# Order of the sections and casting of layer two's weights in a two-layer decoder trunk

### Which function is being tuned?

```python
for i in range(DEPTH):                       # DEPTH = 2, D_MODEL = 1024
    h = rmsnorm(x, norm_pre_g[i])
    if i % N_MIXERS == 0:                    # retention, 8 heads
        branch, xq, gate = retention_branch(h @ ret_w_in[j], positions)
        w_out = ret_w_out[j]
    else:                                    # u * sigmoid(g), conv, layernorm, silu
        branch, xq, gate = conv_branch(h @ conv_w_in[j], conv_dw_w[j], ...)
        w_out = conv_w_out[j]
    xa = memory_attention(xq, mem_k, mem_v)
    y = jnp.concatenate([branch, xa], axis=-1) * jax.nn.silu(gate)
    x = x + rmsnorm(y @ w_out, norm_post_g[i])
```

### What was edited?

The new function order puts three sections of layer one first; after them the layers alternate, and three sections of layer two come last: (0,0), (0,1), (0,2), (1,0), (0,3), (1,1), ..., (0,7), (1,5), (1,6), (1,7). Fifteen weights of layer two, which is all of them, are written by GpSimd's transfers; none is staged. Eleven casts are started at retention steps 17 to 47 (sections (0,1) and (0,2)), four in the first section of layer two. The other lines keep waits and bank choices in keeping with the new order.

```diff
--- before.py
+++ after.py
@@ -28,6 +28,8 @@
 SCALE = 128.0 ** -0.5
 GROW = 2080
 NWS = 3
+LEAD = 3
+CAST_STEPS = (17, 20, 23, 26, 29, 32, 35, 38, 41, 44, 47)
 LN_TILES = (3, 5, 7, 8, 9, 10, 11, 13, 15)
 OUT_ROWS = (12, 13, 14, 15, 0, 1, 2, 3, 4, 5, 6, 7, 8, 9, 10, 11)
 
@@ -73,13 +75,21 @@
     return c, [float(x) for x in cdec]
 
 
+def order(ng):
+
+    lead = min(LEAD, ng)
+    secs = [(0, k) for k in range(lead)]
+    for k in range(ng):
+        secs.append((1, k))
+        if k + lead < ng:
+            secs.append((0, k + lead))
+    return secs
+
+
 def walk(ng, e):
 
 
-    secs = [(0, 0)]
-    for k in range(1, ng):
-        secs += [(0, k), (1, k - 1)]
-    secs.append((1, ng - 1))
+    secs = order(ng)
     e.begin()
     norm_rows(e, 0, 0)
     e.first_cast(1)
@@ -647,10 +657,8 @@
         walk(ng, names)
         wnum = {w: i for i, w in enumerate(names.weights)}
         xnum = {w: i for i, w in enumerate(names.rows)}
-        secs = [(0, 0)]
-        for k in range(1, ng):
-            secs += [(0, k), (1, k - 1)]
-        secs.append((1, ng - 1))
+        secs = order(ng)
+        ahead = {s: secs[i - 1] if i else None for i, s in enumerate(secs)}
         hbuf = {s: i % 2 for i, s in enumerate(secs)}
         hbuf[2, 0] = 1
 
@@ -663,7 +671,7 @@
             src = w_src(w)
             if src in s_cast or src in [w_src(x) for x in staged]:
                 continue
-            if src[:2] == ("out", 1) or src[:2] == ("fm", 1) and src[2] > 0 or src[0] == "ug" and src[1] > 1:
+            if src[:2] in (("out", 1), ("fm", 1)) or src[0] == "ug":
                 s_cast[src] = sem("cast_" + "_".join(str(x) for x in src))
             else:
                 staged.append(w)
@@ -848,7 +856,7 @@
 
                     def norm_turn(self, L, k, c):
                         t.wait_ge(s_hb, N.at("hb", (L, k, c)))
-                        b = 7 if (L, k) in ((1, ng), (2, 0)) or L == 0 and k != 1 else tile_bank()
+                        b = 7 if (L, k) in ((0, 0), (2, 0)) or L == 0 and ahead[L, k][0] == 1 else tile_bank()
                         fill(("tr", L, k, c), b)
                         turned(b, hb[c % 2], 8).then_inc(s_full[b], 1)
 
@@ -1130,8 +1138,8 @@
                         v.wait_ge(*full(("qk", k, hp, c)))
                         if hp == 0 and c == 0:
                             v.wait_ge(s_sin, N.at("sin", (k, 2)))
-                            if k >= 2:
-                                v.wait_ge(*full(("cv", k - 2, 11)))
+                            if k >= LEAD:
+                                v.wait_ge(*full(("cv", k - LEAD, 11)))
                         if len(rotated) >= 2:
                             v.wait_ge(s_qk, N.at("qk", rotated[-2]))
                         rotated.append((k, hp, c))
@@ -1406,8 +1414,7 @@
                     def conv(self, k, cb):
                         b = 3 + cb % 2
                         if cb % 2 == 0 and cb < 8:
-                            before = (0, k + 1) if k + 1 < ng else (1, k - 1)
-                            a.wait_ge(s_res, N.at("res", before + (cb // 2,)))
+                            a.wait_ge(s_res, N.at("res", ahead[1, k] + (cb // 2,)))
                         a.wait_ge(*full(("cv", k, cb)))
                         a.activation(out=convT[:, cb, :], in_=bank(b), func=AF.Identity, bias=dwb[:, cb:cb + 1]
                                      ).then_inc(s_conv, 1)
@@ -1576,8 +1583,6 @@
 
                     def gate_in(self, k, cb):
                         cast_quarters(p, 1, ("ug", k, cb // 2), cb % 2 * 2 + 1, 4)
-                        if k == 0 and cb in (1, 3):
-                            cast()
 
                     def out_half(self, L, k, nb, h):
                         cast_quarters(p, 1, ("out", L, k, nb, h), 0, 1)
@@ -1603,7 +1608,7 @@
                         p.wait_ge(s_nm, N.at("nm", ("p", r)))
                         p.tensor_tensor(out=r_nb[i], in0=r_nm[i], in1=r_rs[i], op=ALU.mult).then_inc(s_rs, 1)
                         N.up("rs", r)
-                        if r in (17, 20, 22, 25, 27, 30):
+                        if r in CAST_STEPS:
                             cast()
 
                     def ln_sum(self, k, cb):
@@ -1796,8 +1801,8 @@
                             q.wait_ge(s_zst, 16 * nseq)
                             q.wait_ge(s_cws, 16 * 12)
                         q.wait_ge(s_gst[cb % 3], 16 * (n // 3 + 1))
-                        if cb == 0 and k + 1 < ng:
-                            q.wait_ge(s_qk, N.at("qk", (k + 1, 3, 3)))
+                        if cb == 0 and ahead[1, k][0] == 0:
+                            q.wait_ge(s_qk, N.at("qk", (ahead[1, k][1], 3, 3)))
                         if n >= 3:
                             q.wait_ge(*full(("cv", (n - 3) // 12, (n - 3) % 12)))
                         for o in range(4):
```

### What did one profiled run look like?

How to read it: one execution, slowest core, us unless ns; L and a number is a source line. 1 busy time by engine, 2 the same in 40 slices (tenths; PEclk the granted TensorE clock), 3 DMA queues, 4 the chain that set the end, 5 groups by cost and what they waited for, 6 DMA issues and landing times.

```text
span 2770.1 us, 49266 instructions; the slowest of 8 cores (2738.9 to 2770.1 us)
## 1 busy us (share of the span) xinstructions
PE 2328.0 (84%) x14864; PEld 1125.7 (41%) x14864; DVE 1217.2 (44%) x2962; ACT 1293.8 (47%) x2663; POOL 482.0 (17%) x845
## 2 busy tenths in 40 slices
PE   3678775679998988989888998989988999988885
PEld 1244342334443445434444445434453445433332
DVE  4254351316543267235563257335563256333424
ACT  2365371334554437254463446345463446444442
POOL 2243241001320024001230014001230013100000
PEclk9899897989999999999999999999999999999998
DMA  7985899984447544665437644665537644675753
GB/s 213 281 278 195 250 180 202 203 213 144 163 151 233 177 160 165 194 198 174 156 134 248 199 149 150 214 201 166 181 119 249 197 141 160 197 210 178 224 167 108
DMA packets 205085, 520.86 MB, mean 188 GB/s; under 512 B 23840, under 2 KB 122272, under 8 KB 178976
## 3 DMA queue, kind: packets, MB, share of 16 engines
q1 hardware_dynamic: 186144, 504.24, 57.5%
q0 software_dynamic: 16960, 12.65, 4.1%
q10 hardware_dynamic: 1728, 0.83, 0.1%
HBM read 458.79 MB, written 84.08 MB: 196 GB/s over the span
## 4 chain that ended last, share of the span: by engine, by line
PE 45%; DMA 18%; issue 9%; DVE 9%; ACT 8%; SPq 5%; POOL 4%; ACTq 1%; DVEq 0%; POOLq 0%
PE psum L835 25%; PE psum L1047 12%; DMA glu_s<-stage 9%; PE psum L938 3%; SPq L1804 3%; DMA WS<-wfm_s 2%; DMA convT<-ret_w_in 2%; DVE G L1144 1%; DVE convT L1175 1%; ACT ON L1459 1%; ACT P L1473 1%; POOL small L1601 1%; POOL QK L1556 1%; PE psum L841 1%; DMA convT<-ret_w_out 1%
## 5 line engine op out<-in xcount | busy, mean ns | idle before, releaser
L835 PE MATMUL psum<-hT,WS 128*128 128x512 bf16 x4128 | 986.7, 389 | 98.1 <-DMA WS<-wfm_s 35.8
L835 PEld LDWEIGHTS psum<-hT,WS 128*128 128x128 bf16 x4128 | 393.5, 99 | 601.6 <-issue 196.8
L1047 PE MATMUL psum<-WS,yT 128*128 128x512 bf16 x2048 | 463.2, 388 | 30.8 <-DVE yT L1189 17.7
L835 PE MATMUL psum<-WS,hT 128*128 128x384 bf16 (+1 forms) x2080 | 433.5, 360 | 40.6 <-ACT V L1368 22.4
L1047 PEld LDWEIGHTS psum<-WS,yT 128*128 128x128 bf16 x2048 | 202.9, 100 | 285.5 <-issue 57.8
L1533 POOL TENSOR_TENSOR small<-small,mhalf 128x1 f32<-128x1 f32 x132 | 77.4, 586 | 1374.9 <-DVE small L1284 739.9
L835 PEld LDWEIGHTS psum<-WS,hT 128*128 128x128 bf16 x2080 | 199.3, 99 | 229.5 <-issue 70.0
L1276 DVE TENSOR_TENSOR convT<-psum,gpost 128x512 f32<-128x512 f32 x128 | 88.5, 692 | 428.3 <-ACT junk L1307 427.8
L1391 ACT ACTIVATE yT<-psum 128x512 bf16<-128x512 f32 x256 | 152.7, 597 | 245.6 <-PE psum L835 245.4
L1556 POOL TENSOR_TENSOR QK<-G 128x512 bf16<-128x512 f32 x128 | 171.0, 1342 | 478.7 <-DVE G L1144 478.0
L1307 ACT ACTIVATE junk<-psum 128x512 bf16<-128x512 f32 x128 | 76.4, 597 | 304.3 <-PE psum L1047 303.7
(11 more groups left out here) (99 smaller groups left out, 2728.5 us busy)
## 6 DMA issues: line engine op xcount, KB each, us to landing
WS<-wo_s SPq DMA_DIRECT2D x60, 1024.0 KB, 5.6
WS<-wfm_s SPq DMA_DIRECT2D x53, 1024.0 KB, 7.5
G<-glu_s SPq DMA_DIRECT2D x384, 135.0 KB, 4.0
WS<-wug_s SPq DMA_DIRECT2D x46, 1024.0 KB, 6.5
X<-x SPq DMA_DIRECT2D x64, 512.0 KB, 6.9
X<-xm_s SPq DMA_DIRECT2D x64, 512.0 KB, 6.6
WS<-wqk_s SPq DMA_DIRECT2D x28, 1024.0 KB, 5.1
CW<-cw_s SPq DMA_DIRECT2D x96, 256.0 KB, 4.9
```

Of the source, the lines that this page charges most:

```text
L835: ins = t.matmul(out, lhsT=l, rhs=r, start=(i == 0), stop=(i == len(pairs) - 1))
L1047: ins = t.matmul(bank(b), lhsT=yT[:, OUT_ROWS[8 * h + i], h_cols(c)], rhs=w_tile(w)[:, i, :], start=(h == 0 and i == 0), stop=(h == 1 and ...
```

### How fast was the old version?

| quantity | value |
|---|---|
| median of 3 runs | 2766.6 us (2759.73 to 2769.34) |
| profiled execution, slowest core's span | 2770.1 us (cores 2738.9 to 2770.1) |
| TensorE busy | 2328.0 us, 84% |
| ScalarE / VectorE / GpSimd busy | 47% / 44% / 17% |
| DMA | 520.86 MB, mean 188 GB/s |
| chain of waits that ended last | PE 45%, DMA 18%, issue 9%, DVE 9%, ACT 8% |

### What was expected?

The prediction took DMA engines to bind the early sections and TensorE the steady part. Its terms, -38, -4, +8 and +3, summed to -31 us, giving 2736 us, with a range of 2710 to 2760 us.

### Did it help?

Run time went down by 1.4%.

The changed kernel takes 2735.5 us (median of 4 runs), the one before 2768.0 us (4 runs): 32.5 us less. The ratio is 0.9861, with a 95% interval of 0.9822 to 0.9900.

A forecast was written before the change was run, and what follows sets the result against it.

The forecast's parts named there:

- the DMA engines bind the early sections: Second and third program sections: DMA share 0.91 over 170 us and 0.83 over 222 us; TensorE binds in the steady part.
- First layer-two section: First section of layer two: 222 to about 184 us (-38), with no on-chip cast left and four output weights cast there.
- the 10 us: First layer-two section: 10 us for its four casts, added to the steady 174 us of a later layer-two section.
- about 60 us of DMA work for six casts: Third layer-one section: its DMA work of 61 us plus about 60 for six casts still fits in 146 us.
- all eleven input copies written before this section starts: Before the first layer-two section: all eleven input weights of layer two are written by the time it starts.
- Second section of the program: Second section: 170 to 166 us (-4), with five casts instead of six and no staging for layer two.
- no staging for layer two: Second section: named with one cast fewer as the reasons for its -4 us, without a size of its own.
- Third layer-one section: Third layer-one section, now with six casts: 146 to 154 us (+8).
- Seams: End of the program: one more seam between two layer-two sections and one less alternation, together +3 us.
- The strongest way to slower: Third layer-one section slowed 24 us, first layer-two section regains only 24, end seams cost 15: about 2782 us.

### Why was the prediction right, and which of its terms were not?

**The main cause of the measured 32.5 us** is that the copies of layer two's input weights are made over two layer-one sections, before the first layer-two section needs them: that section went from 207.8 to 181.4 us. With the copies still spread over both sections but the first three weights staged (loaded and cast on chip), it took 182.8 us; with the new order and the old casting, 201.7; with all eleven copies packed into the second section in the old order, 219.0; packed into the third in the new order, 219.5. A second part, 19.5 us, came in the second section of the program, most of it once the staging of layer two's first weights had left it. Neither half of the change gives the whole: with the new order and the old casting the ratio to the kernel before was 0.9941, with the new casting and the old order 0.9992, with both 0.9861; and with both, but the eleven copies packed into one section, it was 1.0004.

What counts is how closely the copies follow each other. Issued some 16 us apart or more over two sections, a 1 MB copy landed 18.4 us after its issue (median); issued 9 us apart, it landed after 91.2 us, for the copies then landed only one per 17.7 us. In the part of the third section in which they started, the DMA share was 1.08, against 0.90 with the copies spread. The changed kernel and the one with the copies packed into the third section issue the last of them at the same step, so it is the queue ahead of it, and not a later start of the last one, that puts the work into the layer-two section.

**What bounds the kernel there.** The prediction said that the DMA engines bind the early sections, and TensorE the later ones. For the first layer-two section the runs bear this out: with the copies packed, its DMA share was 0.95 and TensorE's longest waits were all for transfers (32.0 us for convolution operands, 23.0 us for feature weights, 9.0 us for an output weight). For the second section it was wrong. The DMA engines were busy there, but that is not what made it long: with a DMA share of 0.81 it took 165.6 us, and with no copies in it and a share of 0.52 still 162.7 us; before the change it took 185.1 us at a share of 0.83. The Trainium skill says in "DMA: Bandwidth & Descriptors", section "Issuing engines are not separate DMA queues", that transfers started by GpSimd and by SyncE run interleaved on the same 16 engines whoever started them. The trace agrees: in the first layer-two section SyncE waited 40.6 us for its own small stores of the convolution's input when GpSimd started no copies there, and 74.5 us when GpSimd started those of four output weights.

**First layer-two section, forecast 222 to about 184 us, -38.** Measured from the last convolution or retention product of the section ahead of it to its own, as all lengths here, it went from 207.8 to 181.4, -26.4. The direction and the reason (no on-chip cast left in it) were right, the size was not. The forecast took its lengths from stretches of the trace (222 us, and 174 for a later layer-two section) that are longer than the sections themselves (207.8 and 146 to 149 us). The mis-sized part is the 10 us that it was to stay above a later layer-two section for its four casts. It stayed about 34 us above one (181.4 against 145 to 149). With those four moved ahead of it the section took 157.8 us, so they cost 23.6 us. No row stood behind the 10 us, and the prediction's own price of about 60 us of DMA work for six casts makes 40 for four. The section's DMA work, its share times its length, fell from 152 to 126 us when they were moved (0.83 of 183, 0.80 of 158): about as much as its time. Three of the four start within 4 us, when the convolution begins and each of its steps needs fresh operands, and the fourth 80 us later. TensorE waited 19.8 us for operands in the changed kernel, and that wait vanished with the casts. The prediction also had all eleven input copies written before this section starts; on core 5 the last of them landed 18 us into it.

**Second section of the program, forecast -4.** It gave 19.5 us, 185.1 to 165.6. One cast fewer is not what did it: with the old six casts and only the order changed it already gained 14.8 us, and with eleven casts and nothing of layer two staged, in the old order, 13.6 us. In both, the staging of layer two's first weights had left that section; in the kernel before, GpSimd stood 18.4 us there waiting for those float32 parts, and while it waits it can't do the small steps that the retention needs from it. TensorE's waits for the retention fit this (us in total, times, longest; the section before the change on core 6, then after it on core 5; ON is the normalized retention output):

```profile
PE psum L1013 <- ACT ON L1459: 12.1, 5, 8.5
```

```profile
PE psum L1021 <- ACT ON L1466: 3.1, 6, 1.1
```

The prediction named "no staging for layer two" and gave it next to nothing. That this blocking is what TensorE felt is read from the traces and wasn't isolated by a run.

**Third layer-one section, which is now the third of the program, forecast +8 for its six casts.** It paid about nothing: 157.7 us with six casts and 157.1 us with none started in it (new order, old casting), though the latter has some staging at its end. The forecast that their work fits was right. With casts at seven of its steps, and at eight instead of five of the section ahead, it took 163.6 us.

**Seams, forecast +3.** The third section in its new place without casts and the section (1,6) behind another of layer two took 157.1 + 167.1 = 324 us with the new order alone, against 315.7 us for the same two sections before: about +8.

**The sum.** That the forecast of 2736 us met the measured 2735.5 us is in part luck. A gain forecast 12 us too large in one section and one forecast 15 us too small in another nearly cancelled, with the third section and the seams off by -7 and +5. The four measured terms add up to -37 us and not to the forecast -31; the median core's time in the profiled executions also fell by 37 us, and the slowest core's, which is the metric, by 29.8, as that core had a lower clock in the first layer-two section. The strongest way to slower was that the third section suffers by 24 us from its casts as the second had, and little comes back. Its premise was wrong: in the second section the casts cost 3 to 8 us (162.7 us with none, 165.6 with five, 170.3 with six, always without staging). Little did come back with the casts packed, but the loss was then in the first layer-two section (219.5 us) and not in the third (161.8 us).

**Not settled.** How much of the gain is due to not staging the first three weights: with them staged and the other casts spread, the ratio was 0.9919 (0.9883 to 0.9956), which overlaps the intervals of the new order alone (0.9920 to 0.9962) and of the whole change (0.9822 to 0.9900). Whether the eleven copies would do as well packed into the second section, with the third free for them to land in, no run tried.

### What carries over to other kernels?

Background transfers are priced by the section that must finish them, not by their sum. The DMA share of a whole section is not enough to tell whether they fit, as it averages over parts in which they can't start: here it was 0.79 while the part in which they started had 1.08. Look at the share of that part, at the time from issue to landing, and at how far apart they land. Here a weight of 1 MB landed about every 17.5 us when several were waiting, so copies issued 9 us apart piled up and those issued 16 us apart did not. When the time to landing grows from about 20 to about 90 us, the backlog will be paid for by the next section's loads. A one-time cost at the start is best spread over sections ahead of its use, and the order of the work can be changed to put one more such section there. In this kernel, starting several such transfers where a stage needs small fresh operands at every step cost 23.6 us. And an engine that stands waiting for a load can't do its other steps: with the staging of three weights gone from the end of the second section it was 14 to 15 us shorter, though no run isolates GpSimd's wait as the reason.

### What did the runs show of the hardware?

GpSimd's transfers that read a float32 weight from DRAM and write it there as bf16 (1024 x 512 elements) landed in the order of their issue. With several waiting, they landed 17.5 and 17.7 us apart on average in the two kernels that issued them 9 us apart; the DMA share was 1.08 in the part of the third section in which one of the two started them.

The transfers of four output weights in the first layer-two section, three of them issued within 4 us at the start of the convolution, cost 23.6 us there. SyncE's small stores suffered with them: its wait for the stores of the convolution's input was 74.5 us with them and 40.6 us without.

In three stretches of the first layer-two section the granted clock was lower the longer TensorE had waited for transfers: 0.83 with the casts packed (core 7, 64.0 us for operands, feature and output weights), 0.93 in the changed kernel (core 5, 30.7 us) and 0.96 with no cast started in it (core 1, 9.6 us). In the changed kernel's profiled execution core 2 had only 0.79 there, and core 3 0.81. This is that stretch on core 2, the slowest one:

```profile
562.00:745.00 183.00, 147.69 (x830) 61.76 (x843) 44.59 (x107) 55.83 (x115) 11.34 (x19) 0.79 0.86 198
```

TensorE's busy time in it is 147.7 us against 138.7 on core 5, with fewer recorded matmuls. The section took 193.8 us on core 2 and 181.4 on core 5. This is not the lower of the clock's two levels (1.2 and 2.4 GHz) granted for more of the time, for cores 2 and 3 had long stretches at 0.81 of full speed, between the two, where core 5 had 1.00 (679 to 712 us). One of them, on core 2:

```profile
679.00:730.00 51.00, 44.34 (x280) 18.77 (x282) 5.53 (x11) 17.94 (x27) 2.01 (x3) 0.81 0.78 195
```

The clock records have this value on these two cores alone, for 266 and 276 us in all and only in the first 770 us, and on no core of the profiled executions of the kernel before and of the five variants. Core 2 waited less for the convolution's operands than core 5 (11.1 against 19.8 us), so the waits don't explain it. Why these two cores were held lower than the other six (0.89 to 0.93 in the section), the traces don't show. So part of the slowest core's 2740.3 us is a delay by a lower clock that no run shows to come from the change.
